# Two gated recurrences of a mixer: heads on the partitions, directions as planes, and GpSimd beside VectorE for the differences

### Which function is being tuned?

```python
def chunk_scan(q, k, v, log_a):
    """S_t = diag(a_t) S_{t-1} + k_t v_t^T, o_t = S_t^T q_t, in chunkwise form."""
...
    def step(state, inp):
        qc, kc, vc, ac = inp
        cum = jnp.cumsum(ac, axis=2)
        o_inter = jnp.einsum('bhtk,bhkv->bhtv', qc * jnp.exp(cum), state)
        diff = cum[:, :, :, None, :] - cum[:, :, None, :, :]
        decay = jnp.where(causal_in_chunk, jnp.exp(jnp.where(causal_in_chunk, diff, 0.0)), 0.0)
        scores = jnp.einsum('bhtk,bhsk,bhtsk->bhts', qc, kc, decay)
        o_intra = jnp.einsum('bhts,bhsv->bhtv', scores, vc)
        last = cum[:, :, -1:, :]
        new_state = jnp.exp(last[:, :, 0, :])[..., None] * state + jnp.einsum(
            'bhsk,bhsv->bhkv', kc * jnp.exp(last - cum), vc)
        return new_state, o_inter + o_intra
...
def bidir_scan(q, k_fwd, k_bwd, v, la_fwd, la_bwd):
    flip = lambda t: jnp.flip(t, axis=2)
    fwd = chunk_scan(q, k_fwd, v, la_fwd)
    bwd = flip(chunk_scan(flip(q), flip(k_bwd), flip(v), flip(la_bwd)))
    return (fwd + bwd).astype(q.dtype)
```

### What does the change do?

A pass now holds all heads that fit on the 128 partitions (four heads of 32 keys in branch c, two of 64 in branch b), and the two directions are two planes along the free axis. Three passes take the place of six. `PAIRS` says how many pairs of heads a pass has; each pair has its own products of 8 levels. The running sums of both directions stand side by side in `Am`, so that one instruction makes the differences of both; VectorE makes those of the first halves of the blocks, GpSimd those of the second halves. At level 7 the forward and backward keys are added and meet the plain queries. Queries and keys of the branches are written in place, without copies by DMA. Steps of the second and third pass are placed every 2.2 rows in place of 1.1, and the banks of the turned keys, the states and the mean moved.

```diff
-DECAY, RECUR, ATTEND = ((16, 2), (34, 2.2)), (8, 1.1), (75, 1.7)
-LEVELS = [(r, lv) for r in range(6) for lv in range(7)]
+DECAY, RECUR, ATTEND = ((16, 2), (34, 2.2)), ((8, 1.1), (65, 2.2)), (75, 1.7)
+LEVELS = [(r, lv) for r in range(3) for lv in range(8)]
+PAIRS = (2, 1, 1)
...
+        scans = list(self.recurrences())
+        first = 4 + 3 * 8 * PAIRS[0]
...
-                            (self.recurrences(), RECUR), (self.attention(), ATTEND))
+                            (scans[:first], RECUR[0]), (scans[first:], RECUR[1]), (self.attention(), ATTEND))
...
+    def halves(a, lv, hf):
         m = 64 >> lv
-        return a.rearrange("p (b m) -> p b m", b=T // (2 * m))
+        return a.rearrange("p i (b m) -> p i b m", m=2 * m)[:, :, :, hf * m:hf * m + m]
...
-        def product(r, lv):
...
-                for n, (r0, nr, _, _) in enumerate(heads):
-                    t = mm(PS[:, product_bank(r, n), cs], both[r0:r0 + nr, 1, cs], both[r0:r0 + nr, 0, cs], True, True)
+                for i in range(2):
+                    rs = slice(nr * (2 * j + i), nr * (2 * j + i) + nr)
+                    t = mm(PS[:, 4 + i, cs], D[rs, 1, cs], D[rs, 0, cs] if lv < 7 else planes[rs, 0, cs], True, True)
...
         def expo(r, lv):
...
-            e.activation(Q[:, :, 0:m], K[:, :, 0:m], ACT.Exp, scale=-s, bias=SC[:, b[0]:b[0] + 1])
-            e.activation(Q[:, :, m:2 * m], K[:, :, m:2 * m], ACT.Exp, scale=s, bias=SC[:, b[1]:b[1] + 1]).then_inc(*up("a_mix", ("expo_q", r, lv)))
-            q.wait_ge(*at(("expo_q", r, lv)))
-            e.activation(K[:, :, 0:m], K[:, :, 0:m], ACT.Exp, scale=-s)
-            e.activation(K[:, :, m:2 * m], K[:, :, m:2 * m], ACT.Exp, scale=s).then_inc(*up("a_mix", ("expo", r, lv)))
+            e.activation(halves(D, lv, 0), halves(D, lv, 0), ACT.Exp, scale=-s)
+            q.wait_ge(*at(("differ_late", r, lv)))
+            e.activation(halves(D, lv, 1), halves(D, lv, 1), ACT.Exp, scale=s).then_inc(*up("a_mix", ("expo", r, lv)))
...
-            tt(blocks(level(r, lv)[:, 1, :], lv), blocks(Am[:, :], lv), ref, SUB).then_inc(*up("d_mix", ("differ", r, lv)))
+            tt(halves(D, lv, 0), halves(sums, lv, 0), middle, SUB).then_inc(*up("d_mix", ("differ", r, lv)))
...
+            if lv == 7:
+                q.wait_ge(*at(("product", *LEVELS[g - 2], PAIRS[r] - 1)))
+                t = tt(D[:, 1, :], keys(r, 0), keys(r, 1), ADD)
+            else:
+                q.wait_ge(*at(("expo", r, lv)))
+                if r == 0:
+                    t = tt(D, planes, D, MUL)
                 else:
+                    tt(halves(D, lv, 0), halves(planes[:, 0:2, :], lv, 0), halves(D, lv, 0), MUL)
+                    t = tt(halves(D, lv, 1), halves(planes[:, 0:3:2, :], lv, 1), halves(D, lv, 1), MUL)
...
+                mk = MASK[:, 128 * (lv - 1):128 * lv].unsqueeze(1).to_broadcast([128, 8, 128])
+                t = e.copy_predicated(SCT[j][:, :, :].rearrange("p i (c t) -> p (i c) t", c=4), mk,
+                                      PS[:, 4:6, :].rearrange("p i (c t) -> p (i c) t", c=4))
...
+        def differ(r, lv):
+            m, g, D = 64 >> lv, 8 * r + lv, level(r, lv)[:, :, :]
+            sums = Am[:, :].rearrange("p (i t) -> p i t", i=2)[:, :, 0:512]
+            middle = Am[:, 0:1024].rearrange("p (i b m) -> p i b m", i=2, m=2 * m)[:, :, :, m:m + 1].to_broadcast([128, 2, T // (2 * m), m])
+            q.wait_ge(*at(("lag", r)))
+            if g > 1:
+                q.wait_ge(*at(("product", *LEVELS[g - 2], PAIRS[LEVELS[g - 2][0]] - 1)))
+            tt(halves(D[:, ::-1, :], lv, 1), halves(sums, lv, 1), middle, SUB).then_inc(*up("p_mix", ("differ_late", r, lv)))
```

More of the change, by code:

```diff
@@ L100, in unit_order @@
         if tag == "bz":
-            c = []
-            for h in (2 * n, 2 * n + 1):
-                c += [(1792 + 64 * h, 64), (2048 + 64 * h, 64)]
+            c = [(1792 + 128 * n, 128), (2048 + 128 * n, 128)]
         else:
@@ L292, in place @@
                 self.turn = 0
-            self.take(four if d < 9 else [3, 5], (at[tag, n], 0), (at[tag, n], 1))
+            self.take(four if d < 9 else [3, 6], (at[tag, n], 0), (at[tag, n], 1))
         self.turn = 0
@@ L335, in projections @@
     def projections(self):
-        late, later, copies = [], [], []
+        late, later = [], []
         for tag, n in DENSE:
@@ L376, in recurrences @@
         yield [("scale", 0, 0), ("expo", 0, 1)]
[L377 to L381, removed]
+        for g, (r, k) in enumerate(LEVELS):
+            for j in range(PAIRS[r]):
+                last = j + 1 == PAIRS[r]
+                one, two, three = [("product", r, k, j)], [], []
+                if (r, k) == (2, 0):
+                    two.append(("read", 1, 0))
+                if j == 0 and g + 1 < len(LEVELS):
@@ L382, in recurrences @@
                     two.append(("scale", *LEVELS[g + 1]))
-                if k < 7 and g + 2 < len(LEVELS):
+                if last and g + 2 < len(LEVELS) and LEVELS[g + 2][1] < 7:
                     two.append(("differ", *LEVELS[g + 2]))
                     three.append(("expo", *LEVELS[g + 2]))
[L386 to L390, removed]
+                if last and k == 2:
+                    two.append(("ends", r))
+                    three.append(("reach_k", r))
+                elif last and k == 3:
@@ L391, in recurrences @@
                     three.append(("turn", r))
[L392 to L395, removed]
+                elif last and k == 4:
                     one.append(("eq", r))
[L397 to L401, removed]
-                    two.append(("reach_q", r))
@@ L403, in recurrences @@
-                if k > 3 and r - 1 in box:
-                    three.append(("norm", *box[r - 1], k - 4))
-                two.append(("collect", r, k))
+                    three.append(("state", r))
+                    three.append(("carry", r))
+                elif last and k == 5:
+                    two.append(("reach_q", r))
+                    if r < 2:
+                        three.append(("lag", r + 1))
+                elif last and (r, k) == (0, 7):
+                    one.append(("read", 0, 0))
@@ new lines, in recurrences @@
+                two.append(("collect", r, k, j))
+                for at_, step in {(1, 0): ((one, 0), (three, 1), (three, 2)), (1, 1): ((one, 3),), (1, 2): ((one, 4), (three, 5), (three, 6)),
+                                  (1, 3): ((two, 7),), (2, 0): ((three, 8),), (2, 1): ((three, 9), (three, 10)),
+                                  (2, 2): ((two, 11),)}.get((r, k), ()):
+                    at_.append(("norm", *(("c", 0), ("c", 1), ("b", 0))[step // 4], step % 4))
+                if (r, k) == (1, 1):
+                    three.append(("read", 0, 1))
@@ L485, in build @@
     GB = place("GB", q0 + 36 * KB, [2, T])
-    QKB = place("QKB", q0 + 40 * KB, [4, 2, T])
+    QKB = place("QKB", q0 + 40 * KB, [2, 3, T])
     OB = place("OB", q0 + 48 * KB, [2, 2, T], F32R)
-    QKC = place("QKC", q0 + 56 * KB, [2, 2, T])
+    KH = place("KH", q0 + 52 * KB, [2, 384])
+    MASK = place("MASK", q0 + 55 * KB, [896], U8)
+    QKC = place("QKC", q0 + 56 * KB, [2, T])
     OC = place("OC", q0 + 56 * KB, [2, 2, T], F32R)
@@ L494, in build @@
     MC = place("MC", f, [NM]); f += 4 * NM
-    MASK = place("MASK", f, [896], U8); f += 1024
     RST, DIST = MC[:, 0:512], MC[:, 512:1408]
-    Am = place("Am", f, [T]); f += 2 * KB
+    Am = place("Am", f, [2 * 513]); f += 4128
     DD = [place(f"DD{i}", f + 4 * KB * i, [2, T]) for i in range(2)]; f += 8 * KB
[L499 to L502, removed]
+    SCT = [place("SCT0", f, [2, T]), place("SCT1", q0 + 60 * KB, [2, T])]; f += 4 * KB
+    KN = place("KN", f, [2, 384]); f += 3 * KB
+    ST = place("ST", f, [6, 64]); f += 6 * 256
     TD = place("TD", f, [8]); f += 64
@@ L555, in w_free, with keys @@
         return None if P.before_in_slot[i] is None else ("w", P.before_in_slot[i])
[L558 to L563, removed]
+    FWD, BWD = Am[:, 513:1025], Am[:, 0:512]
     def scan(r):
[L567 to L572, removed]
+        if r == 0:
+            return (QKC[:, :, :], PC[:, :, :], 32, 0, VC, 1.0 / 16.0, [("ev", U["cqk", 0], m) for m in range(2)], [("decay_c", d) for d in range(2)],
+                    ("vc", 1))
+        n = r - 1
+        return (QKB[:, 1 - n, :, :], ZB[:, 2 * n:2 * n + 2, :], 64, 128 * n, VB, 1.0, [("q_scaled", n), ("kb", n)],
+                [("decay_b", 2 * n + d) for d in range(2)], ("vb", 1))
+    def keys(r, d):
+        return scan(r)[0][:, 1 + d if r else 1, :]
     def level(r, lv):
[L576 to L581, removed]
+        return DD[(8 * r + lv) % 2]
+    def halves(a, lv, hf):
         m = 64 >> lv
-        return a.rearrange("p (b m) -> p b m", b=T // (2 * m))
+        return a.rearrange("p i (b m) -> p i b m", m=2 * m)[:, :, :, hf * m:hf * m + m]
     def branch(kind, n):
@@ L668, in sync_program @@
         load(11)
[L669 to L676, removed]
+        load(12)
         done = 12
```

(140 more changed lines are left out.)

132 lines of the change are left out of this document (48 added, 84 removed).

### What does the profiler show before the change?

The page is one execution under the profiler, slowest core; times in us unless marked ns, Lnnn a source line. Parts: engine busy times, 40 slices in busy tenths (PEclk is TensorE's granted clock), DMA queues, the critical chain, the costliest instruction groups (busy, mean ns, idle before and its releaser), DMA issues.

```text
span 2272.3 us, 29053 instructions
## 1 busy us (share of the span) xinstructions
PE 2220.5 (98%) x11592; PEld 1848.7 (81%) x11592; DVE 1150.9 (51%) x1864; ACT 998.5 (44%) x1888; POOL 1051.0 (46%) x794
## 2 busy tenths in 40 slices
PE   7899999999999999999999999999999999999998
PEld 4788777778988888888888888878888889888887
DVE  4887777736532122477672425431534446725353
ACT  4765566654533223566632322453322336322234
POOL 2544443446454444633454445544444444554444
PEclk9999999999999999999999999999999999999999
DMA  7222233464222232321223222322222222322321
GB/s 285 93 81 106 95 119 130 157 227 181 94 93 93 93 112 93 95 75 57 75 93 111 84 102 93 111 93 93 86 100 93 75 93 78 109 93 84 104 108 58
DMA packets 42663, 239.41 MB, mean 105 GB/s; under 512 B 5024, under 2 KB 7200, under 8 KB 17184
## 3 DMA queue, kind: packets, MB, share of 16 engines
q1 hardware_dynamic: 40096, 232.28, 28.9%
q10 hardware_dynamic: 2432, 5.27, 0.8%
HBM read 225.99 MB, written 8.39 MB: 103 GB/s over the span
## 4 chain that ended last, share of the span: by engine, by line
PE 81%; DVE 11%; ACT 4%; POOL 1%; issue 1%; DMA 1%; DVEq 0%; SPq 0%; ACTq 0%; POOLq 0%
PE PS L741 80%; DVE DD L1890 2%; POOL WL L2641 1%; DVE TG L1896 1%; DVE SQ L1896 1%; PE PS L1165 1%; DVE SCT L2213 1%; ACT WH L1316 1%; DVE HLO L1896 1%; DVE VV L1893 0%; DVE SB L2267 0%; DVE SB L1896 0%; DVE T L1890 0%; DVE PS L1896 0%; DVE X L1890 0%
## 5 line engine op out<-in xcount | busy, mean ns | idle before, releaser
L2641 POOL TENSOR_TENSOR WL<-RAW,WH 128x512 fp32r<-128x512 f32 (+1 forms) x688 | 924.0, 1372 | 1101.0 <-ACT WH L1316 1089.7
L741 PE MATMUL PS<-HHI,WH 128*128 128x512 f32 x1488 | 596.4, 401 | 1.5 <-DVE GB L1896 1.4
L741 PE MATMUL PS<-HHI,WL 128*128 128x512 f32 x1488 | 581.9, 391 | 0.0
L741 PE MATMUL PS<-HLO,WH 128*128 128x512 f32 x1488 | 581.4, 391 | 0.0
L1316 ACT ACTIVATE WH<-RAW 128x512 fp32r<-128x512 f32 (+1 forms) x688 | 378.3, 613 | 392.3 <-PE PS L741 376.5
L741 PEld LDWEIGHTS PS<-HHI,WH 128*128 128x128 f32 x1488 | 280.6, 189 | 72.5 <-issue 10.0
L741 PEld LDWEIGHTS PS<-HHI,WL 128*128 128x128 f32 x1488 | 280.3, 188 | 59.7
L741 PEld LDWEIGHTS PS<-HLO,WH 128*128 128x128 f32 x1488 | 280.7, 189 | 56.8 <-issue 2.4
L741 PE MATMUL PS<-UF,WH 128*128 128x512 f32 (+1 forms) x832 | 224.0, 357 | 0.0
L1890 DVE TENSOR_TENSOR T<-PS,R 128x512 f32<-128x512 f32 x112 | 76.9, 690 | 218.1 <-PE PS L741 210.2
L741 PEld LDWEIGHTS PS<-UF,WH 128*128 128x128 f32 x832 | 148.3, 189 | 22.8
(11 more groups left out here) (360 smaller groups left out, 3492.7 us busy)
## 6 DMA issues: line engine op xcount, KB each, us to landing
RAW<-in_wts SPq DMA_DIRECT2D x190, 1024.0 KB, 4.8
FW<-in_wts SPq DMA_DIRECT2D x6, 1024.0 KB, 17.4
spill<-T SPq DMA_DIRECT2D x24, 256.0 KB, 3.2
RAW<-in_wts SPq DMA_DIRECT2D x8, 768.0 KB, 4.2
GT<-spill SPq DMA_DIRECT2D x20, 256.0 KB, 4.9
X<-in_xt SPq DMA_DIRECT2D x2, 1024.0 KB, 9.1
out_x<-X SPq DMA_DIRECT2D x8, 256.0 KB, 2.3
X<-in_xt SPq DMA_DIRECT2D x2, 768.0 KB, 8.1
```

Of the source, the lines that this page charges most:

```text
L741: return e.matmul(o_, l, r, start=start, stop=stop)
L2641: return e.tensor_tensor(o_, a, b, f)
```

### How long did it take before?

| | before |
|---|---|
| median of 3 runs | 2272.03 us (2271.94 to 2275.05) |
| the profiled execution | 2274.05 us |
| its span | 2272.3 us |
| PE busy | 2220.5 us (98%) |
| DVE busy | 1150.9 us (51%) |
| ACT busy | 998.5 us (44%) |
| POOL busy | 1051.0 us (46%) |
| granted TensorE clock, mean | 0.994 |

### Faster or slower?

About level: a run takes 0.21% less time than it did.

The changed kernel takes 2267.61 us (median of 11 runs, 2265.16 to 2272.92) where the one before takes 2272.12 us: 0.9979 of its time, with an interval of 0.9971 to 0.9987. That is 4.5 us less. The profiled execution has a span of 2265.8 us, 6.5 us less than before.

The account below looks back on a forecast made before the run. The prediction took TensorE to bound the kernel between 60 and 450 us, busy for 365.87 of 390 us. From 2272 us it took 10 us of TensorE's work and 7 us of its waits: 2255 us, range 2243 to 2267.

Parts of the forecast that it names:

- Products, turned keys, states and reads save TensorE 10 us: TensorE's own work: levels about 14 us less, more and smaller products of states and reads give back 4 us, net 10.
- VectorE 50 us lighter, ScalarE 50 us, GpSimd 32 us heavier: Scaling, differences and exponentials in 21 rounds for 42: VectorE and ScalarE about 50 us less each; GpSimd's 21 differences add 32.
- Lighter engines and more room take 7 us of TensorE's 24.1 us of idle time: TensorE between 60 and 450 us: of its waits for the masked copies and the rest of 24.1 us, 7 us go.
- The danger named: GpSimd's differences delay its weight parts and the exponentials; TensorE waits two thirds of 32 us: 2283 us (slower: 0.06).

### Why was the prediction wrong?

The forecast was 2255 us with a range of 2243 to 2267 and a chance of 0.87 for faster. The direction was right; the time measured was 2267.61 us, just outside, and the gain 4.5 us where 17 were forecast.

- **"Products, turned keys, states and reads save TensorE 10 us": the mechanism held, the size was too small.** Counted from the start of each record to the start of the next, less idle time, these groups took 64.5 us before and 50.6 us after, 13.9 us less. One level of one head of branch b took 0.81 us (208.34 to 209.15 us), so two heads 1.62 us; one level of two heads takes 1.09 us after (228.34 to 229.43 us). The forecast took 1.07 and 1.25 us from busy times of groups and so put the saving of the levels at 14 us. A group's busy time is not what it adds to the engine's time: that level of 0.81 us shows 1.05 us, as its last record still runs when the next product has begun. By start times the products of all levels went from 45.8 to 36.3 us, 9.5 us. It expected states and reads to cost 4 us more, while they and the turned keys cost 18.7 us before and 14.3 after, 4.4 us less. The two misses partly cancel.
- **"VectorE 50 us lighter, ScalarE 50 us, GpSimd 32 us heavier": the directions held, two sizes were too large.** From 60 to 480 us VectorE fell from 324.3 to 288.3 us (36 us), ScalarE from 266.0 to 210.2 us (56 us), and GpSimd rose from 189.4 to 214.6 us (25 us). The forecast halved VectorE's scaling; in branch b a level now takes two instructions of 1229 ns where it took one of 1489 ns for half as many heads, so that part fell from 41.7 to 33.3 us alone.
- **"Lighter engines and more room take 7 us of TensorE's 24.1 us of idle time": this step failed.** From 60 to 480 us it was 24.1 us after as well (21.8 us up to 450 us, where the forecast had read it). The waits for the recurrences did fall, from 17.1 to 6.8 us, but those for the attention's weights and the norms rose from 4.5 to 15.2 us. A share of busy time is no measure of them: VectorE and ScalarE did 36 and 56 us less work in this stretch, and TensorE waited as long. Where its waits lie, and how long they are, changes with the placement of the steps. With the second and third pass placed every 1.6 rows in place of 2.2 the kernel took 2258.6 us; with both begun 5 rows later 2270.4 us; with that start and 1.3 rows 2277.8 us, all with the same work, differently placed (the changed kernel: 2267.6 us). With VectorE's and GpSimd's part of the branches' norms moved one slot behind ScalarE's root, VectorE's waits for it fell from 23.9 to 4.2 us, and TensorE was idle for 25.9 us: the stalls had moved to the masked copies.
- **TensorE's clock was no term of the sum, and it is the largest one missed.** Behind each of the changed kernel's six waits of 1.9 to 4.0 us the profile shows products at 1.2 GHz (before there were four such waits, of 2.1 to 6.1 us): 36.6 us of busy time at that level, 19.6 us before. The mean granted clock fell from 0.9946 (39 runs) to 0.9911 (11 runs), 8 us of time. This is the main cause of the small gain: TensorE's work at full clock fell by 14.8 us (2210.6 to 2195.8), its idle time by nothing, and the clock took 8.5 us of it back in the profiled execution. Against the forecast of 17 us, the work gave 4.8 us more, the idle time 7 us less and the clock 8.5 us less, which leaves 6.3 us. How far the clock can move the time of one program shows in the kernel with the norms' steps spread: 2255.6 us in a run at 0.996 and 2270.6 us in a run at 0.990. Why it was lower in the changed kernel stays open: with the norms' steps spread there were seven waits of 1.8 us and more for the change's six, and only 18.8 us at the lower level.
- **The danger named, GpSimd's differences holding up the weights' low parts and the exponentials (2283 us), did not come.** ScalarE waited only 6.0 us for them, TensorE waited 0.3 us for the weights' low parts (0.5 us before), and with these differences given back to VectorE the kernel took 2276.9 us, 9.3 us more, with TensorE idle for 32.4 us. Since placement alone changes the time by as much, how much of the 9.3 us is GpSimd's own help stays open.

What also stays open is which placement is best, and which meeting of steps makes which stall: the placements differ by single waits (5.1 us for masked copies here, 7.0 us for the attention's weights there), and no rule for them was found. Leaving out the norms' 16 table loads made the kernel 13.3 us faster (2254.3 us), half of it through idle time (5.4 us less) and half through the clock (7 us less); as placement alone moves the time by 9 to 10 us, it does not show how much of this the loads and roots are worth by themselves. The change also moved the PSUM banks of the turned keys, the states and the mean, and no run takes that back alone.

### What carries over to other kernels?

Where TensorE is busy for over 90% and the rest is a merged list of steps, account for a change in three sums: TensorE's work at full clock, its idle time, and the time lost at the lower clock. The last does not follow from the idle time (24.1 us of it came with a mean clock of 0.9946 before and of 0.9911 after) and differs between runs of one program, so take it from the mean clock of several runs. Take the cost of small products from start to start on the timeline, as overlapping records swell a group's busy time. And judge a new arrangement of work only after trying it at several places in the schedule: here the placement alone was worth -9 to +10 us, more than the change itself.

### What did the runs show of the hardware?

**Two products on different rows overlap.** Four float32 products over 128 rows of 128 columns took 0.81 us, eight over 64 rows, in turns on two sets of rows and into two banks, 1.09 us; 0.20 against 0.14 us each. In the single records, those over 128 rows start one by one, 0.11 us apart; those over 64 rows start in pairs, 5 to 7 ns within a pair and 0.11 us from pair to pair. The timelines of before and after:

```profile
208.34 1.05 PE L741 MATMUL PS<-DD 128*128 128x128 f32 x8
209.15 0.36 PE L741 MATMUL PS<-WH,HHI 128*128 128x256 f32 x1
```

```profile
228.34 1.16 PE L732 MATMUL PS<-DD 64*128 64x128 f32 x16
229.43 0.50 PE L732 MATMUL PS<-HHI,WH 128*128 128x512 f32 x1
```

The Trainium skill states that weight loads overlap running products where the row groups differ ("TensorE: Matmul & The Clock Gate", Part 3, "The mechanism"); these rows agree, with 0.14 us for 0.20 us each. At 32 rows there was no further gain (17.6 us for 224 records, 17.5 us at 64); there too the kernel issues them in pairs, and no run tries four at a time.

**A stall is followed by the lower clock in one profile and not in another.** Waits of 2.48 us before 116.86 us and of 1.02 and 1.43 us before 147.48 us stood in the profile of the changed kernel, and waits of the same lengths within 0.01 us, up to 4 us earlier, in that of the kernel whose norms' steps were spread. In the first both places were followed by the lower clock:

```profile
117.00:124.00 7.00, 7.00 (x29) 5.63 (x30) 3.66 (x5) 5.74 (x10) 6.70 (x5) 0.51 0.03 14
...
148.00:155.00 7.00, 7.00 (x41) 6.78 (x39) 6.28 (x8) 1.29 (x3) 0.00 (x0) 0.53 0.18 74
```

In the second neither was; there the granted clock, the third number from the right, was 1.00 from 116 to 124 us and from 143 to 152 us:

```profile
116.00:124.00 8.00, 7.80 (x56) 6.32 (x57) 5.20 (x8) 6.58 (x12) 7.35 (x6) 1.00 0.07 29
143.00:152.00 9.00, 8.33 (x81) 7.96 (x82) 8.93 (x12) 5.51 (x8) 3.28 (x2) 1.00 0.25 103
```

The products over 32 rows themselves did not lower it: from 62 to 117 us, with level after level of them, the granted clock was 1.00.

**VectorE's operations with two inputs in SBUF wait for GpSimd.** The difference of 128x512 elements took 0.68 us with GpSimd idle and up to 1.78 us with GpSimd busy for all of it; GpSimd's own differences took 1.04 to 2.04 us. The two do not share evenly but take turns. Of VectorE's 21 differences and its 28 scalings of this size in branch b, the 27 that started while a GpSimd instruction was running ended 0.546 to 0.553 us after that instruction did; the other 22 took 0.68 to 0.70 us, even where a GpSimd instruction began 0.04 us after them. The masked copies, one of whose inputs lies in PSUM, kept to 1.28 to 1.34 us either way. Minimum, median and maximum of one instruction in ns:

```profile
L1869 DVE TENSOR_TENSOR DD<-Am x21: 678/1454/1784, 72.3 to 385.3; 128x512 f32<-128x512 f32 x21
L2608 POOL TENSOR_TENSOR DD<-Am x21: 1041/1487/2040, 74.1 to 386.5; 128x512 f32<-128x512 f32 x21
```

That the two engines share their way into SBUF, and that VectorE's instructions with two SBUF inputs contend for it, the Trainium skill states ("GPSIMD Engine Reference", Specifications); the trace agrees, with 0.68 against 1.78 us. So the gain of sharing out the differences was small in busy time: VectorE's 42 halves took 41.8 us when it made them all, and its 21 halves 24.6 us beside GpSimd's 30.7 us.
